# Pool mixer, groups 1 to 3: the value and gate products as seven block products per two units instead of eight

### What does this kernel compute?

```python
hn = rmsnorm(h, norm_w[0])                # h: 528 x 1024
v, gate = split(hn @ pool_w_in)           # 1024 x 4096
# per group g: a causal mean over 2, 4, 8 or 16 tokens of v, minus v,
# times the group's 512 x 512 weight, times the scale and silu(gate)
y = z @ pool_w_out                        # 2048 x 1024
h = h + y
```

### What was edited?

In groups 1 to 3 the eight value and gate units of a group become four pairs. A pair is a product of 2 x 2 blocks: two units by two halves of the inner dimension by two halves of the tokens. It is done as seven block products (of four tiles, three passes each, 84 matmuls) with sums of blocks ahead of them and sums of the results behind, as in Winograd's form of Strassen's method. That makes 84 matmuls for two units where there were 96. Each product has one of eight PSUM banks.

- Ahead of group 1, VectorE makes the normalised input (xls) and GpSimd four sums of its blocks, and ScalarE and VectorE split seven operands (four matmul tiles x 264 tokens each) into high and low parts.
- For each pair GpSimd makes four sums of weight blocks (128 x 512) and two of the seven low parts (128 x 512); VectorE makes the other five low parts; ScalarE makes all seven high parts, and copies two of the products out of PSUM (128 x 264).
- VectorE sums five times with a PSUM operand (128 x 264) and GpSimd twice without one (128 x 264).
- The window sums are spread over the pairs 1 to 3, a step behind each product, in place of following each value unit.
- The pieces of the group and output weights are made behind the products of the last pair. Group 0 is computed as before.

The core of the diff:

```diff
+        MIXED_PLAN = ((s2_x, 5), (x11, 3), (s1_x, 2), (s3_x, 4), (x12, 6), (s4_x, 7), (x22, 1))
+        MIXED_BANKS = [bank[:, x, 0:HALF_T] for bank in (aux, aux2, acc[0], acc[1]) for x in range(2)]
+        t1 = sqs[:, :, :].rearrange("p s t -> p (s t)")[:, 0:512].rearrange("p (k n) -> p k n", k=4)
+        t2 = sqs[:, :, :].rearrange("p s t -> p (s t)")[:, 512:1024].rearrange("p (k n) -> p k n", k=4)
+        t3 = xns[:, :, :].rearrange("p s t -> p (s t)")[:, 0:512].rearrange("p (k n) -> p k n", k=4)
+        t4 = xns[:, :, :].rearrange("p s t -> p (s t)")[:, 512:1024].rearrange("p (k n) -> p k n", k=4)
...
+        WINDOWS = [PAIRS_A * (G + 4) for G in range(NG)]
+        def window_step(G, b):
+            return PRODUCTS + b * 19 // WINDOWS[G]
...
+            def sums(what):
+                if what == 1:
+                    pool.wait_ge(xs_vector, KT)
+                    pool.tensor_tensor(s1_f, n21, n22, ALU.add).then_inc(sum_made, 1)
+                elif what == 2:
+                    pool.wait_ge(sum_made, 1)
+                    pool.tensor_tensor(s2_f, s1_f, n11, ALU.subtract).then_inc(sum_made, 1)
+                elif what == 3:
+                    pool.tensor_tensor(n21, n11, n21, ALU.subtract).then_inc(sum_made, 1)
+                else:
+                    pool.wait_ge(sum_made, 2)
+                    pool.tensor_tensor(s4_f, n12, s2_f, ALU.subtract).then_inc(sum_made, 1)
+            def weight_sum(q, what):
+                j = {1: 2, 2: 0, 3: 3, 4: 6}[what]
+                if what == 1:
+                    mixed_landed(pool, q)
+                if q:
+                    pool.wait_ge(dve_low, dve_lows(q - 1, j))
+                if what == 1:
+                    mm = pool.tensor_tensor(t1, mixed_block(q, 1, 2), mixed_block(q, 1, 1), ALU.subtract)
+                elif what == 2:
+                    pool.wait_ge(sum_made, 4 * q + 5)
+                    mm = pool.tensor_tensor(t2, mixed_block(q, 2, 2), t1, ALU.subtract)
+                elif what == 3:
+                    mm = pool.tensor_tensor(t3, mixed_block(q, 2, 2), mixed_block(q, 1, 2), ALU.subtract)
+                else:
+                    pool.wait_ge(sum_made, 4 * q + 6)
+                    mm = pool.tensor_tensor(t4, mixed_block(q, 2, 1), t2, ALU.subtract)
+                mm.then_inc(sum_made, 1)
+            def weight_low(q, j):
+                pool.wait_ge(half_made, products_before(q, j) + 1)
+                pool.tensor_tensor(mixed_half(wlo, q, j), mixed_source(q, j), mixed_half(whi, q, j),
+                                   ALU.subtract).then_inc(pool_low, 1)
+            def output_sum(G, p, half):
+                q = pair_of(G, p)
+                own = part[q % 2]
+                pool.wait_ge(part_copied, parts_copied(q, 2))
+                if half:
+                    pool.wait_ge(y_read, outputs_read(q, 3))
+                    pool.tensor_tensor(gate_or_v(G, p, 1)[0], gate_or_v(G, p, 1)[1], own[1][:, :],
+                                       ALU.add).then_inc(y_added, 1)
+                else:
+                    pool.wait_ge(y_read, outputs_read(q, 0))
+                    pool.tensor_tensor(gate_or_v(G, p, 0)[0], own[2][:, :], own[1][:, :],
+                                       ALU.add).then_inc(y_added, 1)
+            for G in range(1, NG):
+                q = pair_of(G, 0)
+                if G == 1:
+                    sums(1)
+                    sums(2)
+                    sums(3)
+                    sums(4)
+                weight_sum(q, 1)
+                weight_sum(q, 2)
+                weight_sum(q, 3)
+                weight_sum(q, 4)
+                for p in range(PAIRS_A):
+                    q = pair_of(G, p)
+                    if p < PAIRS_A - 1:
+                        weight_sum(q + 1, 1)
+                        weight_sum(q + 1, 2)
+                    weight_low(q, 4)
+                    weight_low(q, 5)
+                    if p == 0:
+                        pool.wait_ge(lin_done, UNIT_AT[G])
+                        for buf in vz:
+                            pool.memset(buf[:, 0:META], 0.0).then_inc(pads_ready, 1)
+                    output_sum(G, p, 0)
+                    if p < PAIRS_A - 1:
+                        weight_sum(q + 1, 3)
+                    output_sum(G, p, 1)
+                    if p < PAIRS_A - 1:
+                        weight_sum(q + 1, 4)
...
+            def mixed_pair(G, p):
+                q = pair_of(G, p)
+                for j, (x, ready) in enumerate(MIXED_PLAN):
+                    n = PRODUCTS * p + j
+                    if n in (4, 6):
+                        pe.wait_ge(acc_done[n // 2 - 2], UNIT_AT[G] // 2)
+                    if n >= 8:
+                        bank_read(q - 1 if j else q - 2, j - 1 if j else PRODUCTS - 1)
+                    if q == 0:
+                        pe.wait_ge(xs_vector, KT + ready)
+                    if j in DVE_LOW:
+                        pe.wait_ge(dve_low, dve_lows(q, j))
+                    else:
+                        pe.wait_ge(pool_low, pool_lows(q, j))
+                    hi, lo = mixed_half(whi, q, j), mixed_half(wlo, q, j)
+                    for k in range(4):
+                        mm = products(pe, mixed_bank(q, j), (hi[:, k, :], lo[:, k, :]),
+                                      (x[0][:, k, :], x[1][:, k, :]), k == 0, k == 3)
+                    mm.then_inc(mixed_done, 1)
...
+            def half_hi_of(q, j):
+                G, p = q // PAIRS_A + 1, q % PAIRS_A
+                h = PRODUCTS * p + j
+                if h < 2 * PIECES:
+                    act.wait_ge(lin_done, unit_of(G - 1, last_unit(A_PIECES - PIECES + h // 2)) + 1)
+                else:
+                    act.wait_ge(mixed_done, products_before(q, j) - 2 * PIECES + 1)
+                if j in (1, 4, 5):
+                    mixed_landed(act, q)
+                else:
+                    act.wait_ge(sum_made, 4 * q + 4 + {0: 2, 2: 1, 3: 3, 6: 4}[j])
+                act.activation(mixed_half(whi, q, j), mixed_source(q, j), ACT.Copy).then_inc(half_made, 1)
...
+            def half_lo_of(q, j):
+                dve.wait_ge(half_made, products_before(q, j) + 1)
+                dve.tensor_tensor(mixed_half(wlo, q, j), mixed_source(q, j), mixed_half(whi, q, j),
+                                  ALU.subtract).then_inc(dve_low, 1)
+            def operand_norm(k):
+                dve.scalar_tensor_tensor(out=xls[:, k, 0:T], in0=h[:, k, :], scalar=vec1[:, NW0 + k:NW0 + k + 1],
+                                         in1=rstd[:, :], op0=ALU.mult, op1=ALU.mult).then_inc(xs_vector, 1)
...
+            def window_part(G, b):
+                n, step = divmod(b, G + 4)
+                v = (vpad + vz)[n]
+                q = pair_of(G, n // 2)
+                if step == 0:
+                    if n % 2 == 0:
+                        dve.wait_ge(y_added, 2 * q + 2)
+                    dve.wait_ge(y_read, outputs_read(q, 5 + n % 2))
+                    if n >= 2:
+                        dve.wait_ge(pads_ready, 4 + 2 * G)
+                    window_sum(G, n, v, 0)
+                elif step == 1 and n:
+                    u_lo(G, n - 1)
+                elif n == 0 and step == G + 3:
+                    return
+                else:
+                    window_sum(G, n, v, step if n == 0 else step - 1)
+            def mixed_vector(G, p):
+                q = pair_of(G, p)
+                s1, s5, u2 = (tile[:, :] for tile in part[q % 2])
+                (y12, y11), (y22, y21) = gate_or_v(G, p, 0), gate_or_v(G, p, 1)
+                for j in range(PRODUCTS):
+                    if j not in (0, 2):
+                        dve.wait_ge(mixed_done, products_before(q, j) + 1)
+                    if j == 1:
+                        if q >= 2:
+                            dve.wait_ge(y_added, 2 * q - 3)
+                        dve.wait_ge(part_copied, parts_copied(q, 1))
+                        dve.tensor_tensor(u2, mixed_bank(q, 0), s1, ALU.add).then_inc(y_read, 1)
+                    elif j == 3:
+                        dve.wait_ge(y_read, outputs_read(q, 0))
+                        dve.tensor_tensor(y21, mixed_bank(q, 3), u2, ALU.add).then_inc(y_read, 1)
+                    elif j == 4:
+                        dve.tensor_tensor(y11, mixed_bank(q, 4), s1, ALU.add).then_inc(y_read, 1)
+                    elif j == 5:
+                        dve.wait_ge(y_added, 2 * q + 1)
+                        dve.tensor_tensor(y12, mixed_bank(q, 5), y12, ALU.add).then_inc(y_read, 1)
+                    elif j == 6:
+                        dve.wait_ge(y_added, 2 * q + 2)
+                        dve.tensor_tensor(y21, mixed_bank(q, 6), y21, ALU.add).then_inc(y_read, 1)
+                    if j == 2:
+                        half_lo_of(q, 6)
+                    elif j > 2 and p < PAIRS_A - 1:
+                        half_lo_of(q + 1, j - 3)
+                    elif p == PAIRS_A - 1 and j in (3, 5):
```

(177 more changed lines are left out.)

242 lines of the change are left out of this document (169 added, 73 removed).

### Where does the old version spend its time?

One profiled execution on the slowest core, in us unless ns is written; L12 is line 12 of the kernel. 1 busy time (PEld: TensorE's weight loads), 2 busy tenths in 40 slices (PEclk: granted clock), 3 DMA queues, 4 the chain that ended last, 5 costly groups with the idle time before them and its releaser, 6 DMA issues.

```text
span 1541.3 us, 29779 instructions
## 1 busy us (share of the span) xinstructions
PE 1526.5 (99%) x12343; PEld 1368.3 (89%) x12343; DVE 1045.9 (68%) x1750; ACT 577.6 (37%) x1038; POOL 360.1 (23%) x333
## 2 busy tenths in 40 slices
PE   9999999999999999999999999998999999999998
PEld 9999999999998899899898898887888988888887
DVE  6656565775867678676887678777615787787346
ACT  5323222353354244434445455472112256541121
POOL 0000000020422124032342124334430043343510
PEclk9999999999999999999999999999999999999999
DMA  5322322323333334323334143554234334562331
GB/s 171 110 83 84 104 88 83 110 82 103 98 115 91 103 102 119 111 84 101 94 112 148 60 136 96 164 159 128 84 108 137 98 114 148 148 169 82 121 125 55
DMA packets 151859, 170.75 MB, mean 111 GB/s; under 512 B 6348, under 2 KB 122480, under 8 KB 151728
## 3 DMA queue, kind: packets, MB, share of 16 engines
q1 hardware_dynamic: 119728, 138.71, 29.4%
q10 hardware_dynamic: 31920, 29.97, 6.6%
q0 software_dynamic: 80, 0.20, 0.0%
HBM read 151.82 MB, written 17.04 MB: 110 GB/s over the span
## 4 chain that ended last, share of the span: by engine, by line
PE 48%; DMA 2%; DVE 1%; issue 0%; ACTq 0%; ACT 0%
PE acc L415 13%; PE acc L417 13%; PE acc L416 13%; PE aux L417 1%; PE aux L416 1%; PE aux L415 1%; PE aux L1420 1%; DMA p_turn<-sqs 1%; DMA pt_second<-p_turn 1%; PE aux L1463 1%; DMA p_turn<-xns 1%; PE aux L1438 1%; PE aux L1439 0%; PE aux L1386 0%; PE aux L643 0%; PE aux L645 0%
## 5 line engine op out<-in xcount | busy, mean ns | idle before, releaser
L415 PE MATMUL acc<-xhis,whi 128*128 128x264 f32 (+2 forms) x1848 | 609.0, 330 | 0.0
L417 PE MATMUL acc<-xhis,wlo 128*128 128x264 f32 (+2 forms) x1848 | 601.9, 326 | 0.0
L416 PE MATMUL acc<-xlos,whi 128*128 128x264 f32 (+2 forms) x1848 | 601.8, 326 | 0.0
L415 PEld LDWEIGHTS acc<-xhis,whi 128*128 128x128 f32 x1848 | 348.1, 188 | 29.5 <-issue 0.6
L417 PEld LDWEIGHTS acc<-xhis,wlo 128*128 128x128 f32 x1848 | 347.9, 188 | 29.2
L416 PEld LDWEIGHTS acc<-xlos,whi 128*128 128x128 f32 x1848 | 348.2, 188 | 27.1
L410 POOL TENSOR_TENSOR wlo<-raw,whi 128x1024 fp32r<-128x1024 f32 x84 | 206.7, 2462 | 371.9 <-DVE whi L2612 371.9
L406 ACT ACTIVATE whi<-raw 128x1024 fp32r<-128x1024 f32 x158 | 164.0, 1048 | 131.5 <-PE acc L417 119.3
L410 DVE TENSOR_TENSOR wlo<-raw,whi 128x1024 fp32r<-128x1024 f32 x81 | 99.8, 1235 | 36.9 <-ACT whi L406 36.7
L2290 DVE TENSOR_TENSOR wlo<-raw,whi 128x1024 fp32r<-128x1024 f32 x77 | 95.0, 1236 | 27.3 <-ACT whi L406 27.1
L2612 DVE CAST whi<-raw 128x1024 fp32r<-128x1024 f32 x84 | 61.4, 733 | 54.0 <-PE acc L417 53.8
(11 more groups left out here) (394 smaller groups left out, 2781.1 us busy)
## 6 DMA issues: line engine op xcount, KB each, us to landing
raw<-in_w_in SPq DMA_DIRECT2D x38, 1024.0 KB, 5.6
raw<-in_hgrn_w_in SPq DMA_DIRECT2D x32, 1024.0 KB, 5.9
raw<-in_pool_w_in SPq DMA_DIRECT2D x15, 1024.0 KB, 5.6
raw<-in_pool_w_out SPq DMA_DIRECT2D x8, 1024.0 KB, 5.0
raw<-in_hgrn_w_out SPq DMA_DIRECT2D x8, 1024.0 KB, 5.1
raw<-in_w_out SPq DMA_DIRECT2D x8, 1024.0 KB, 5.0
v_turn<-vb ACTq DMA_DIRECT2D x8, 544.0 KB, 2.7
raw<-in_pool_w_grp SPq DMA_DIRECT2D x4, 1024.0 KB, 5.1
```

The source lines that it names most:

```text
L415: pe.matmul(dst, stat[0], mov[0], start=first, stop=False)
L416: pe.matmul(dst, stat[0], mov[1], start=False, stop=False)
L417: return pe.matmul(dst, stat[1], mov[0], start=False, stop=last)
```

### How long did it take before?

| what | value |
|---|---|
| time, median of 3 runs (lowest, highest) | 1543.18 us (1542.56, 1544.84) |
| span of the profiled execution | 1541.3 us |
| busy: PE, PE weight load | 1526.5 us (99%), 1368.3 us (89%) |
| busy: DVE, ACT, POOL | 1045.9 us (68%), 577.6 us (37%), 360.1 us (23%) |
| DMA moved | 170.75 MB, 111 GB/s |

### What did the forecast say?

The prediction took the added-up SBUF work of GpSimd and VectorE to bound the pairs: 55 us a group on average, 165 us for three instead of 140, so 25 us slower, 1568 us, 1537 to 1598 us in 8 of 10 cases.

### Faster or slower?

Slower: a run takes 3.6% more time than it did.

The change makes the kernel slower: 1598.31 us (median of 4 runs, 1597.63 to 1600.59) against 1544.01 us before, a ratio of 1.0359 with a 95% interval of 1.0341 to 1.0377. That is 54 us more. The profiled execution has a span of 1598.8 us against 1541.3 us.

What follows compares the result with a forecast made beforehand.

Steps and rivals of the forecast that it cites:

- The main cause: In the pairs: GpSimd's work and VectorE's operations with both operands in SBUF don't run side by side; 59, 62, 65 us per group.
- What the change removes: On TensorE's path: 144 matmuls at 0.121 us go, 17.4 us; a group's value and gate part takes 40.7 us instead of 46.5.
- The pairs themselves: Pair stages of groups 1 to 3: 55 us on average, 165 us for three groups instead of 140.
- The first step that failed: End of each group's pairs: some 4 us a group can trail into the next stage.
- The second step that failed: Ahead of group 1: group 0's output units can hide the normalising and splitting; nothing added.
- The clock: TensorE where the change acts: granted clock of 1.00, matmuls of 0.121 us each.
- The way to the other side: GpSimd's operations mostly fall into VectorE's PSUM sums and idle time; 12 of 17.4 us stay, 1531 us; chance of faster 0.18.

### Why was the prediction right in direction and short by half?

The prediction was 1568 us, 25 us slower; measured were 1598 us, 54 us slower. The pairs cost what was forecast; two terms that the sum put at nothing, at both ends of the pairs, cost 17.1 and 13.5 us and make up the miss.

**The main cause, as forecast.** The change gives GpSimd work that reads SBUF while VectorE has operations with two operands in SBUF, and the two exclude each other. With GpSimd's operations replaced by fills of the same length, which read nothing, the kernel took 1552.5 us against 1540.9 us before on the same chip: 43 of the 54 us were gone, and VectorE's window sum went from 1414 ns to 703 ns. The 11.6 us that were left say that the change would not have paid without the contention either. The Trainium skill, page "SBUF — State Buffer", section "Who interferes with whom", says that a VectorE instruction with two SBUF inputs contends with a GpSimd instruction that reads SBUF, and not with one that only writes it. These two runs agree: 1414 ns beside operations that read, 703 ns beside fills.

**What the change removes.** The prediction took 144 matmuls at 0.121 us off the path, 17.4 us, and 40.7 us for a group's pairs. With GpSimd's work cut to short fills a group's pairs took 40.61 us, 17.2 us less in all. This held.

**The pairs themselves.** The prediction added GpSimd's work and VectorE's operations with two SBUF operands up to 59, 62 and 65 us a group and took 55 us on average. The three stages took 52.76, 55.19 and 56.94 us, 55.0 on average, and cost 25.8 us where 25 were forecast. That it met so closely is in part luck: VectorE's 36, 40 and 44 operations at 0.71 us make 25.6, 28.4 and 31.2 us and not the 27, 30 and 33 that went into the sums, and the 7 us taken off for a trail and for some overlap were not worked out. The added-up work is also what answers when it is changed: with GpSimd's two low parts of a pair given to VectorE, where they are shorter, the stages took 49.6 to 53.2 us and the kernel 1589.4 us, although VectorE was hardly ever idle.

**The first step that failed: "Some 4 us a group can trail into the next stage".** It was taken off the pairs as if the next stage could hide it, and nothing was added there. The size was about right: VectorE finished 5.0, 4.5 and 5.0 us into the group-weight stage. But nothing hides it: the group's weight needs the low part of the last value tile, which comes at the end of that trail. TensorE waited 3.73, 3.28 and 3.72 us for it, and the three group-weight stages took 52.0 us instead of 35.0: 17.1 us that the sum doesn't have. With the fills they took 41.1 us. Group 1's stage after the change, and then with the fills (stretch, length, busy us and count of TensorE's matmuls and weight loads, VectorE, ScalarE and GpSimd, granted clock, DMA share, GB/s):

```profile
161.70:178.90 17.20, 13.47 (x97) 13.26 (x97) 12.71 (x19) 5.66 (x8) 0.36 (x1) 0.90 0.21 69
147.62:161.54 13.92, 11.92 (x98) 11.70 (x97) 10.89 (x16) 5.66 (x8) 0.00 (x0) 1.00 0.29 84
```

So about 11 of the 17 us come from the contention. Half of these are the lower clock behind the longer waits: for the same matmuls TensorE was busy for 41.3 us in the three stages, and for 35.8 with the fills. The 6 that remain I put down to VectorE's order, in which a low part of a weight piece (1.21 us), a gate and two evictions stand between the last window and its low part; no run changed that order.

**The second step that failed: "which the output units of group 0 can hide, I add nothing".** The two stages of group 0 in which the normalised input, its sums and its seven operands are made took 13.5 us longer (11.8 in the output stage). The largest part, 6.4 us, is the same contention: two low parts of 3.06 and 3.48 us beside GpSimd's sums stood in front of an eviction that TensorE waited 3.29 us for; with the fills the output stage took 28.9 us instead of 35.3. Another 3.2 us are the length of GpSimd's sums: with short fills it took 25.7 us. The path is seen in the trace: ScalarE waits in order for GpSimd's second weight sum (until 97.2 us) ahead of two operands that VectorE waits for, with another eviction behind them, which TensorE waited 2.79 us for; that wait stayed with the fills of the same length (2.98 us) and was gone with the short ones. The last 3.9 us stayed with the short fills too. In the trace eight normalisations of 0.72 us stand in VectorE's order among the evictions, and TensorE waited 1.52 us for a low part of a weight piece behind them; no run changed that order.

**The clock.** The prediction had 1.00 throughout. After the change the granted clock reads 0.50 in nine stretches of the Pool mixer, each behind a wait of TensorE of 1.81 to 3.73 us. Behind the 3.73 us wait in group 1's group-weight stage (columns as above):

```profile
166.70:170.10 3.40, 3.33 (x15) 3.33 (x16) 1.16 (x2) 0.67 (x2) 0.00 (x0) 0.50 0.84 299
170.20:173.60 3.40, 3.40 (x31) 3.40 (x30) 2.42 (x4) 0.65 (x1) 0.00 (x0) 1.00 0.01 3
```

15 matmuls in 3.4 us instead of about 28 (at 0.121 us), some 1.6 us lost each time that TensorE had enough to do. The transfers of the first line (DMA share 0.84) are not the reason: at 101.8 us the share is 0.02 and the matmuls are as slow. With the fills there was one such stretch in the Pool mixer, at another place (75 us), and with the short fills one (299 us). So the lower clock follows from the longer waits and is part of their price, though not every wait brings it: with the fills none stood behind one of 2.98 us. In the group-weight stages it cost the 5.5 us named above; in all it is at most some 15 us (147 matmuls in the nine stretches, each 0.1 us longer) of the 54. How much of the rest reached the time can't be parted here, because in the pairs TensorE waits for the other engines anyway.

**The way to the other side.** 1531 us had GpSimd's operations fall into VectorE's PSUM sums and idle time. There was too little of it: in group 3's pairs VectorE was busy for 35.9 us with the fills, 8.4 of them sums with a PSUM operand. By that a stage of 40.7 us leaves some 13 us, an estimate, for GpSimd's 32 us (20 operations of 1.29 us and 8 of 0.75, about the shortest seen after the change). Even with hardly any work on GpSimd, none of it reading, the kernel took 1538.5 us (one run) against 1540.9 us before on the same chip, so 12 us of gain were not there to be had in this arrangement.

### What carries over to other kernels?

Before work goes to an idle GpSimd, add the length of its operations that read SBUF to that of VectorE's operations with two SBUF operands in the same stage, and compare the sum, not each engine's own, with the time of the engine that bounds the stage: here each engine's own work fitted into the 40.7 us that TensorE needs, and a stage took 55 us on average. Then look at what stands at both ends: work that trails out of a stage is free only if nothing at the head of the next stage needs it, and the preparation ahead of the first stage competes in the same way. In the profile such a case shows as a mean duration that doubled at an unchanged shape while the idle time stays near zero.

### What did the runs show of the hardware that was not expected?

A VectorE operation's price beside GpSimd doesn't go by its size: window sums of 16 columns took 725 ns on average beside GpSimd's operations, and of 528 columns 1414 ns, where an operation of 16 columns took 176 ns and one of 528 took 709 ns before; either waits 0.5 to 0.7 us on average. GpSimd pays too: its operations of 512 elements took up to 1744 ns on average where the shortest in the same group took 1290. Fills on GpSimd cost VectorE nothing that can be seen: 703 ns with GpSimd occupied for 30 of 43 us.
